# Weight units loaded as two halves, and intermediates of the up projection in other banks

### Which function is being tuned?

```
# first block, twice: conditioned norm, hx @ w_in, attention + pooling + convolution, @ w_out
# second block:
mod = silu(c) @ w_mod + b_mod                  # conditioning: sh1, sc1, g1, sh2, sc2, g2
h = rms_norm(x) * (1 + sc1) + sh1
q, k, v, u, gates = split(h @ w_in)            # attention and S5 scan, merged
x = x + g1 * (merged @ w_out)
h2 = rms_norm(x) * (1 + sc2) + sh2
up = causal_dwconv(h2 @ w_up, conv_w, conv_b)  # 3 taps
val, gt = split(up)
x = x + g2 * ((silu(gt) * val) @ w_down)
```

### What does the change do?

A unit is loaded by two transfers, one for each half of its columns, with a semaphore for each buffer and half. The transfer of a half is asked for when that half of the unit before it in the buffer has been subtracted. In the up projection the result of silu and the product are written to banks 4 and 5 of PSUM, no longer to SBUF. These banks held the conditioning row, which now lies in banks 6 and 7 in two passes of half its length; its weights are laid out for that, in 18 steps where there were 17. Some semaphores of the two attention stages are joined into one each.

```diff
-    raw_in = [sem("raw_in0"), sem("raw_in1")]
+    raw_in = [[sem(f"raw_in{slot}{half}") for half in "ab"] for slot in range(2)]
...
+        def raw_half(slot, half, weights):
+
+            part = slice(HALF * half, HALF * (half + 1))
+            sp.dma_start(RAW[slot][:, part], weights[:, part]).then_inc(raw_in[slot][half], 16)
...
             def two(i):
                 for s in range(2):
-                    sp.wait_ge(split_ready, 2 * (u0 - 1) + 4 * i + 2 * s)
-                    sp.dma_start(RAW[s][:], w[ds(first // 2 + i, 1), s].rearrange("a p n -> (a p) n")) \
-                        .then_inc(raw_in[s], 16)
+                    weights = w[ds(first // 2 + i, 1), s].rearrange("a p n -> (a p) n")
+                    for half in range(2):
+                        sp.wait_ge(split_ready, 2 * (u0 - 1) + 4 * i + 2 * s - 1 + half)
+                        raw_half(s, half, weights)
...
-            act.wait_ge(raw_in[slot], 16 * (u // 2 + 1) + 8 * per * i)
+            act.wait_ge(raw_in[slot][half], 16 * (u // 2 + 1) + 8 * per * i)
             run(WH[slot][:, part], RAW[slot][:, part], ACT.Copy).then_inc(high_ready, 1)
...
             act.wait_ge(sem("ffn_conv"), 2 * (2 * i + m) + 2)
-            run(FT[:, 2 * m + 1, :], FT[:, 2 * m + 1, :], ACT.Silu).then_inc(sem("ffn_silu"), 1)
+            run(BANK[4 + m][:, 0:T], FT[:, 2 * m + 1, :], ACT.Silu).then_inc(sem("ffn_silu"), 1)
             act.wait_ge(sem("ffn_prod"), 2 * i + m + 1)
-            run(tile(FH, 2 * i + m), FT[:, 4 + m, :], ACT.Copy).then_inc(sem("ffn_hi"), 1)
+            run(tile(FH, 2 * i + m), BANK[4 + m][:, T:T2], ACT.Copy).then_inc(sem("ffn_hi"), 1)
...
-            if e == 0:
-                row_vector("up", 0, 4, UNIT)
+            half, unit = e // 9, e % 9 - 1
+            if unit < 0:
+                row_vector("up", e, 6, HALF)
                 return
             place = row_landed("up", e)
-            row_sum(mod_col(175 + e, 2), place, place, 4, UNIT).then_inc(sem("row_used"), 1)
-            if e == 16:
-                row_bias(ROW_ALL["up"], 176, 16, 2, 3).then_inc(sem("row_out"), 1)
+            for r in range(2):
+                m = 2 * unit + r
+                weights = place[:, HALF * r:HALF * (r + 1)]
+                last = row_sum(mod_col(176 + m, 2) if half else ROW_PART[:, m:m + 1], weights, weights, 6, HALF)
+            last.then_inc(sem("row_used"), 1)
+            if e == 17:
+                row_bias(ROW_ALL["up"], 176, 16, 2, 3, 0).then_inc(sem("row_out"), 1)
...
-                    mul(FT[:, 4 + m, :], FT[:, 2 * m, :], FT[:, 2 * m + 1, :]).then_inc(sem("ffn_prod"), 1)
+                    mul(BANK[4 + m][:, T:T2], FT[:, 2 * m, :], BANK[4 + m][:, 0:T]).then_inc(sem("ffn_prod"), 1)
                     dve.wait_ge(sem("ffn_hi"), 2 * i + m + 1)
-                    sub(tile(FL, 2 * i + m), FT[:, 4 + m, :], tile(FH, 2 * i + m)).then_inc(sem("ffn_lo"), 1)
...
+                    sub(tile(FL, 2 * i + m), BANK[4 + m][:, T:T2], tile(FH, 2 * i + m)).then_inc(sem("ffn_lo"), 1)
```

More of the change, by code:

```diff
@@ L99, in lay_out @@
     out["w_rows"] = np.concatenate([rows_of(early, 0), rows_of(early, 1), rows_of(mods[96:128]),
-                                    rows_of(mods[128:144], 0), rows_of(mods[128:144], 1), rows_of(mods[176:192])])
+                                    rows_of(mods[128:144], 0), rows_of(mods[128:144], 1), rows_of(mods[176:192], 0), rows_of(mods[176:192], 1)])
     rows = rows_of(mods[80:96])
@@ L343, in build @@
     ROW_UP = [ROW_EXTRA[:]]
-    ROW_STAGES = {"in0": (ROW_IN0, 34), "out0": (ROW_OUT0, 34), "in1": (ROW_IN1, 33), "out1": (ROW_OUT1, 18), "up": (ROW_UP, 17)}
+    ROW_STAGES = {"in0": (ROW_IN0, 34), "out0": (ROW_OUT0, 34), "in1": (ROW_IN1, 33), "out1": (ROW_OUT1, 18), "up": (ROW_UP, 18)}
     ROW_FIRST, ROW_LANDED = {}, {}
@@ L457, in mod_load @@
                 .then_inc(sem(f"mod_in{s}"), 16)
+        def raw_half(slot, half, weights):
+            part = slice(HALF * half, HALF * (half + 1))
+            sp.dma_start(RAW[slot][:, part], weights[:, part]).then_inc(raw_in[slot][half], 16)
         def first_unit(n):
-            if n >= 2:
-                sp.wait_ge(split_ready, 2 * (n - 2) + 2)
-            sp.dma_start(RAW[n % 2][:], dram["w_in0"][n]).then_inc(raw_in[n % 2], 16)
+            for half in range(2):
+                if n >= 2:
+                    sp.wait_ge(split_ready, 2 * (n - 2) + half + 1)
+                raw_half(n % 2, half, dram["w_in0"][n])
         sp.dma_start(R2[:, 0:8192], dram["xin"]).then_inc(sem("x_in"), 16)
@@ L531, in row_up @@
         def row_up(e):
-            if e == 0:
-                row_cond("up", e, slice(2, 3))
+            if e % 9 == 0:
+                row_cond("up", e, slice(2, 3), e // 9)
             else:
-                row_load("up", e, dram["w_rows"][80 + e - 1])
+                row_load("up", e, dram["w_rows"][80 + 8 * (e // 9) + e % 9 - 1])
         row_in0(0)
@@ L546, in two @@
                 for s in range(2):
-                    sp.wait_ge(split_ready, 2 * (u0 - 1) + 4 * i + 2 * s)
-                    sp.dma_start(RAW[s][:], w[ds(first // 2 + i, 1), s].rearrange("a p n -> (a p) n")) \
-                        .then_inc(raw_in[s], 16)
+                    weights = w[ds(first // 2 + i, 1), s].rearrange("a p n -> (a p) n")
+                    for half in range(2):
+                        sp.wait_ge(split_ready, 2 * (u0 - 1) + 4 * i + 2 * s - 1 + half)
+                        raw_half(s, half, weights)
             def unit(i, t):
-                sp.wait_ge(split_ready, 2 * (u0 - 1) + 2 * t + 8 * i)
-                sp.dma_start(RAW[t % 2][:], w[ds(first // 2 + t // 2 + 2 * i, 1), t % 2].rearrange("a p n -> (a p) n")) \
-                    .then_inc(raw_in[t % 2], 16)
+                weights = w[ds(first // 2 + t // 2 + 2 * i, 1), t % 2].rearrange("a p n -> (a p) n")
+                for half in range(2):
+                    sp.wait_ge(split_ready, 2 * (u0 - 1) + 2 * t + 8 * i - 1 + half)
+                    raw_half(t % 2, half, weights)
             def one(n):
-                sp.wait_ge(split_ready, 2 * (u0 + n - 1))
-                sp.dma_start(RAW[n % 2][:], dram[name][n]).then_inc(raw_in[n % 2], 16)
+                for half in range(2):
+                    sp.wait_ge(split_ready, 2 * (u0 + n - 1) - 1 + half)
+                    raw_half(n % 2, half, dram[name][n])
             if name in ("w_in0", "w_in1"):
@@ L620, in stream @@
                         row_up(0)
-                    elif i % 2 and 5 <= i < 37:
+                    elif i % 2 and 5 <= i < 39:
                         row_up((i - 3) // 2)
@@ L638, in _ @@
                         mod_load(BUF_SSM[b], b, M_SSM + t)
-                    sp.wait_ge(split_ready, 2 * (u + 8 + t) + 2)
-                    sp.dma_start(RAW[t % 2][:], w[10 + t]).then_inc(raw_in[t % 2], 16)
+                    for half in range(2):
+                        sp.wait_ge(split_ready, 2 * (u + 8 + t) + 1 + half)
+                        raw_half(t % 2, half, w[10 + t])
                     j = t // 4
@@ L819, in pool_product @@
             u = U_IN[l] + POOL_
-            pe.wait_ge(raw_in[u % 2], 16 * (u // 2 + 1))
+            for half in range(2):
+                pe.wait_ge(raw_in[u % 2][half], 16 * (u // 2 + 1))
             pe.wait_ge(sem("cv_pool"), l + 1)
@@ L908, in attention @@
                     last = nc.tensor.transpose(BANK[6][:, P * c:P * (c + 1)], PP[g % 2][0][:, P * c:P * (c + 1)], IDENT)
-                last.then_inc(sem(nm + "_tr"), 1)
+                last.then_inc(sem("at_tr"), 1)
                 if g + 2 < steps:
@@ L939, in attention @@
                                             v[:, h, P * c:P * (c + 1)], start=c == 0, stop=c == nk // P - 1)
-                last.then_inc(sem(nm + "_pv"), 1)
+                last.then_inc(sem("at_pv"), 1)
             pe.wait_ge(sem(nm + "_exp"), steps)
@@ L1318, in exps @@
                 nk = jobs[g % J][1]
-                act.wait_ge(sem(nm + "_nb"), g + 1)
+                act.wait_ge(sem("at_nb"), 32 * l + g + 1)
                 b = g % 2
@@ L1326, in head_squares @@
             def head_squares(h):
-                act.wait_ge(sem(nm + "_pv"), J * (h + 1))
+                act.wait_ge(sem("at_pv"), 32 * l + J * (h + 1))
                 if h:
@@ L1386, in attention @@
                 h, s, nk = g // J, g % J, jobs[g % J][1]
-                act.wait_ge(sem(nm + "_tr"), g + 1)
+                act.wait_ge(sem("at_tr"), 32 * l + g + 1)
                 run(AT[g % 2][:, 0:nk], BANK[6][:, 0:nk], ACT.Copy).then_inc(sem(nm + "_at"), 1)
@@ L2081, in maxima @@
                 V.tensor_scalar(NB[:, 2 * b:2 * b + 2], MX[:, 2 * b:2 * b + 2], -0.125, None, ALU.mult) \
-                    .then_inc(sem(nm + "_nb"), 1)
+                    .then_inc(sem("at_nb"), 1)
             def head(h):
@@ L2615, in up_turn @@
                     dve.wait_ge(sem("ffn_silu"), 2 * i + m + 1)
```

(12 more changed lines are left out.)

### What did one profiled run look like?

The page is one execution under the profiler, slowest core; times in us unless marked ns, Lnnn a source line. Parts: engine busy times, 40 slices in busy tenths (PEclk is TensorE's granted clock), DMA queues, the critical chain, the costliest instruction groups (busy, mean ns, idle before and its releaser), DMA issues.

```text
span 3120.1 us, 50669 instructions
## 1 busy us (share of the span) xinstructions
PE 2952.9 (95%) x19441; PEld 2532.5 (81%) x19441; DVE 1696.7 (54%) x2723; ACT 1441.2 (46%) x2239; POOL 1809.5 (58%) x756
## 2 busy tenths in 40 slices
PE   6899999999899989999978999999998999999998
PEld 4688886777687978888767988899987888888887
DVE  2487973555423769158578786673625555553000
ACT  3222223566322522268546675575445555554333
POOL 1244443322333654455656555667786888888887
PEclk9899999999899999999988999999999999999999
DMA  9766322111665793233765775444554666655555
GB/s 371 313 256 273 143 96 81 68 68 62 260 253 213 306 396 123 83 124 122 282 230 208 263 265 205 144 151 160 176 202 166 238 229 234 225 200 183 194 190 186
DMA packets 89739, 619.50 MB, mean 199 GB/s; under 512 B 9936, under 2 KB 11264, under 8 KB 18304
## 3 DMA queue, kind: packets, MB, share of 16 engines
q1 hardware_dynamic: 88448, 612.36, 53.2%
q10 hardware_dynamic: 1152, 5.24, 0.5%
HBM read 615.44 MB, written 2.12 MB: 198 GB/s over the span
## 4 chain that ended last, share of the span: by engine, by line
issue 58%; POOL 41%; POOLq 1%; PE 0%; DVE 0%; DVEq 0%
POOL w_low L666 41%; POOLq L661 1%; POOLq L665 0%; POOLq L666 0%; PE bank L701 0%; PE bank L702 0%; DVE region L1853 0%; DVE region L1856 0%; DVEq L1853 0%; POOLq L2642 0%
## 5 line engine op out<-in xcount | busy, mean ns | idle before, releaser
L666 POOL TENSOR_TENSOR w_low<-raw,w_high 128x1024 fp32r<-128x1024 f32 x752 | 1809.3, 2424 | 1303.8 <-ACT w_high L1208 1301.9
L1208 ACT ACTIVATE w_high<-raw 128x1024 fp32r<-128x1024 f32 x752 | 783.1, 1055 | 976.6 <-PE bank L714 382.8
L712 PE MATMUL bank<-h,w_high 128*128 128x256 f32 (+1 forms) x2816 | 955.2, 339 | 18.7 <-POOL w_low L666 17.3
L713 PE MATMUL bank<-h,w_high 128*128 128x256 f32 (+1 forms) x2816 | 937.1, 333 | 0.0
L714 PE MATMUL bank<-h,w_low 128*128 128x256 f32 (+1 forms) x2816 | 937.0, 333 | 0.0
L712 PEld LDWEIGHTS bank<-h,w_high 128*128 128x128 f32 x2816 | 539.5, 192 | 99.4 <-issue 25.3
L701 PE MATMUL bank<-h,w_high 128*128 128x512 f32 x1664 | 594.7, 402 | 12.6 <-POOL w_low L666 8.1
L713 PEld LDWEIGHTS bank<-h,w_high 128*128 128x128 f32 x2816 | 539.7, 192 | 50.2 <-issue 0.7
L714 PEld LDWEIGHTS bank<-h,w_low 128*128 128x128 f32 x2816 | 538.9, 191 | 51.0
L702 PE MATMUL bank<-h,w_low 128*128 128x256 f32 x1664 | 468.4, 281 | 0.0
L701 PEld LDWEIGHTS bank<-h,w_high 128*128 128x128 f32 x1664 | 315.3, 190 | 96.7 <-POOL w_low L666 16.2
(11 more groups left out here) (256 smaller groups left out, 3494.4 us busy)
## 6 DMA issues: line engine op xcount, KB each, us to landing
raw<-in_w_in SPq DMA_DIRECT2D x172, 1024.0 KB, 4.8
raw<-in_w_up SPq DMA_DIRECT2D x88, 1024.0 KB, 4.7
region<-in_w_mods SPq DMA_DIRECT2D x76, 1024.0 KB, 6.1
region<-in_w_rows SPq DMA_DIRECT2D x55, 1024.0 KB, 7.9
raw<-in_w_out SPq DMA_DIRECT2D x48, 1024.0 KB, 4.8
raw<-in_w_down SPq DMA_DIRECT2D x48, 1024.0 KB, 4.7
row_extra<-in_w_rows SPq DMA_DIRECT2D x41, 1024.0 KB, 7.0
row_extra<-in_w_half_rows SPq DMA_DIRECT2D x22, 512.0 KB, 5.1
```

The lines of the kernel that those rows point to most:

```text
L666: nc.gpsimd.tensor_tensor(WL[s][:, part], RAW[s][:, part], WH[s][:, part], ALU.subtract) \
L712: nc.tensor.matmul(bank[:, 0:n], WH[slot][:, w], h, start=first and j == 0, stop=False)
L713: nc.tensor.matmul(bank[:, 0:n], WH[slot][:, w], l, start=False, stop=False)
L1208: return nc.scalar.activation(out, in_, func, **kw)
```

### What were the times without the change?

| what | value |
|---|---|
| time, median of 3 runs (lowest to highest) | 3117.34 us (3112.94 to 3127.66) |
| the profiled execution's own time | 3121.88 us |
| its span in the profile | 3120.1 us |
| PE (TensorE matmul) busy | 2952.9 us, 95% |
| POOL (GpSimd) busy | 1809.5 us, 58% |
| DVE (VectorE) busy | 1696.7 us, 54% |
| ACT (ScalarE) busy | 1441.2 us, 46% |
| a load of a unit, issue to landing, median | 4.7 to 4.8 us |

### What happened to the run time?

The changed kernel took 3077.63 us (median of 4 executions, 3073.73 to 3088.41), the kernel before 3119.98 us beside it (median of 4). The profiled execution of the change took 3088.41 us, the slowest of its four, so the two profiles differ by only 33.5 us (3120.1 to 3086.6 us of span).

A forecast was written before the change was run, and what follows sets the result against it. Only TensorE's waits for split weights were priced as recoverable; its other idle time was taken to stay. Banks 0, down projection 8, elsewhere 6: 3117 - 14 = 3103 us, range 3087 to 3118 us.

The forecast's parts named there:

- has other releasers and stays: Whole run: TensorE's idle time other than its waits for split weights was taken to stay, giving no gain.
- half loads close the gap in the down projection: Down projection: first half landing two to four us earlier mostly closes GpSimd's 34.9 us and TensorE's 8.5 us waits: 8 us.
- a quarter, 6 us, of the 27 us: Outside the down projection: half loads get a quarter of TensorE's 27 us of waits for split weights: 6 us.
- the moves into banks bring 0 us: Up projection: matmuls idle 5.1 us, only 0.7 us for split weights; the bank moves give the end 0 us.
- The product did become several times shorter: Up projection: the 1989 ns product should become several times shorter, but only ScalarE and VectorE wait for it.
- The strongest way to the other side: Conditioning-weight stages: slower half transfers land later, doubling the 27 us and losing the gain there: about 3140 us; no own chance.

### Why was the prediction wrong?

The main cause of the gain is the loading of weight units in halves: with silu, product and conditioning row left where they were in the kernel before, it measured 0.9874 and 0.9855 of the time before in two runs, the whole change 0.9869 and 0.9863. The direction and the mechanism were forecast; the size, 14 us, was a third of the 42 us measured.

The step that failed is the one that let the waits of TensorE's matmuls for split weights stand for everything that half loads could give: all other idle time of TensorE "has other releasers and stays", and its busy time was not in the sum at all. These waits fell by 15.0 us in the profile (35.5 to 20.5 us), just about the 14 us of the forecast, but the profile became 33.5 us shorter. The other 18.5 us were 10.5 us of idle time listed under other releasers or under none, and 8.0 us of busy time. About 4 us of the 33.5 us lie in the first stages and appear without half loads as well. In the kernel the work of ScalarE and of the sync engine stands in one order each, and an earlier load lets what stands behind it go earlier too (argued, not isolated).

A row that the forecast did not read lay nearer. Before each matmul its weights are loaded into TensorE, and these weight loads (PEld) have waits of their own. Before:

```profile
PEld bank L701 <- POOL w_low L666: 36.5, 57, 6.8
PEld bank L712 <- POOL w_low L666: 16.8, 8, 10.2
```

After:

```profile
PEld bank L722 <- POOL w_low L676: 10.9, 5, 7.8
PEld bank L711 <- POOL w_low L676: 6.4, 5, 3.6
```

They fell by 36.0 us, beside 33.5 us of span; with both halves asked for together by 21.4 us (19.8 us of span), with both copied together by 17.8 us (15.3 us of span). Over all seven profiles taken after the first, the fall of these waits misses the fall of the span by 0.4 to 7.7 us, that of the matmuls' waits by 13.7 to 28.2 us. That does not prove the path, and part of it may be chance.

- Forecast: half loads close the gap in the down projection, 8 us, as TensorE's listed waits for split weights there. Right in kind, mis-sized: in the change ScalarE's 157.6 us of waits for loads disappeared, and the stage became 11.7 us shorter. The stretch read for the forecast, 2860 to 3110 us, held 8.5 us of these waits; the whole stage held 9.7 us in 10.3 us of idle time, and 1.5 us of busy time went too. Before and after, over the whole run:

```profile
L701 PE MATMUL bank<-ffn,w_high 128*128 128x512 f32 x704 | 250.3, 399 | 10.3 <-POOL w_low L666 9.7
```

```profile
L711 PE MATMUL bank<-ffn,w_high 128*128 128x512 f32 x704 | 248.8, 399 | 0.0
```

- The stage was 11.7 to 14.0 us shorter in all six profiles with half loads (the change and the half loads alone, two each, and two kernels with a part of the change taken away), also where the first half was not asked for early or not copied by itself. These matmuls show 248.8 us and no idle time there as well: nothing was left to gain, so either part was enough.
- Forecast: a quarter, 6 us, of the 27 us of TensorE's waits outside the down projection, because the long ones looked like stage boundaries. These waits did fall by 6.5 us (27.0 to 20.5 us; by 5.3 us if all 9.7 us of the down projection are left out), but partly by luck: in the second layer of the first block, where units and conditioning weights share the queue, they fell from 22.2 to 13.3 us, and one of 5.2 us came new at the entry to the second block. The rows from 1000 to 1600 us, before and after:

```profile
PE bank L712 <- POOL w_low L666: 14.8, 6, 10.0
PE bank L701 <- POOL w_low L666: 7.4, 3, 6.4
```

```profile
PE bank L722 <- POOL w_low L676: 9.5, 3, 7.6
PE bank L711 <- POOL w_low L676: 3.8, 2, 3.3
```

- The time outside the down projection fell by 21.8 us (33.5 less 11.7), 10.9 us of it in that second layer. There, in 90 us of the kernel before and 85 us of the change, the transfers went from 366 to 389 GB/s and ScalarE's waits for units from 32.9 to 21.0 us. In a second profile of the change that layer gave 5.7 us, so its share is known to some microseconds only. The joined semaphores of the two attention stages, in the first block, were never run by themselves; they can have no part in the 11.7 us of the down projection, but a part in the first block is not excluded.
- Forecast: the moves into banks bring 0 us, as the matmuls had 5.1 us of idle time there. Right within this change: half loads with and without them measured the same. Wrong as a reading of the profile: in the kernel before, the moves alone gave 0.9958 (0.9944 to 0.9972), 13 us, nearly all in the up projection. There the matmuls went from a median of 395 ns with some of 504 ns to 391 ns for each. The half loads remove the long ones too (at most 404 ns in the change), so the two gains do not add. Most of the 13 us is a faster steady pace, whose cause is open: from 2450 to 2800 us the kernel before made 987 of these matmuls, the change 992 without breaks at the slower pace, the moves alone 1010.
- The product did become several times shorter, 1989 to 430 ns, with one input now in a bank. The Trainium skill, "SBUF — State Buffer", section "SBUF: two separate sides", says that a VectorE instruction with two inputs in SBUF and a GpSimd instruction that reads SBUF lock each other out for whole instructions; the trace agrees, as the product took 425 ns at the least and 2415 ns at the median (2450 to 2800 us, before), just the 2.4 us of a subtraction, and 430 ns on average once one input lay in a bank.
- The strongest way to the other side, that halves move fewer bytes per second and land later beside conditioning loads, shows itself when one part of the change is taken away. With both halves asked for only after the whole unit before was subtracted, the second layer became 7.1 us longer than before, and the kernel took 0.9928 of the time before; with each half copied only when both had landed, 13.3 us and 0.9973, both at 361 GB/s there (366 GB/s before). In the change itself it is overcome: the first half is asked for one subtraction earlier and copied when it lands.

One part stays open. The two profiles explain 33.5 of the 42 us. The profiled execution was the slowest of its four, and no execution of the change near 3075 us was profiled. The two steady paces of the matmuls, told below, are worth about 9 us over the up projection; the down projection ran at the slower one in every profile with half loads. They are not the whole spread: one execution of the half loads alone ran most of the up projection at the faster pace and took 3084.48 us, where the fastest beside it took 3069.05 us.

### What carries over to other kernels?

A buffer that passes through several engines can be handed back in the pieces in which they work: ask for each piece when it is free and consume it when it lands. Both ends have to be split; in a busy queue one of them alone lost most of the gain here (0.9928 and 0.9973 of the time before, where both gave 0.9869). When pricing such a change from a profile, take the listed waits of the last engine as a lower bound. For TensorE, read the waits of the weight loads beside those of the matmuls (here 53.3 and 35.5 us). And look at the spread of the durations: in the up projection of the kernel before, TensorE was busy for 349.9 of 350 us, and yet some matmuls of 512 columns took 504 ns where others took 391 ns; these were short waits that count as busy.

### What did the runs show of the hardware?

TensorE ran through the same matmuls at different steady paces while it waited for nothing and the granted clock was 1.00, the upper of its two levels, 2.4 GHz. Windows of the up projection (busy us and instruction counts of PE, PEld, DVE, ACT, POOL; granted clock, DMA share, GB/s), with silu, product and conditioning row in banks and whole units (the banks alone):

```profile
2500.00:2550.00 50.00, 50.00 (x290) 44.05 (x290) 21.10 (x45) 29.34 (x46) 42.34 (x19) 1.00 0.66 239
```

and with the change:

```profile
2500.00:2550.00 50.00, 50.00 (x285) 43.33 (x284) 21.63 (x47) 28.82 (x44) 42.88 (x19) 1.00 0.65 226
```

290 matmuls fit into 50 us, or 285. The pace is kept until a wait comes. In the up projection of the kernel before, which has 30 breaks of about a tenth of a microsecond from 2450 to 2800 us, the stretches between the breaks run at the one pace or the other. In the second run of the half loads alone, all 723 matmuls of 512 columns from 2450 to 2700 us took 390 to 392 ns; then TensorE waited 0.29 us once (timeline, start and duration in us):

```profile
2738.28 0.28 PE L712 MATMUL bank<-h,w_low 128*128 128x256 f32 x1
2738.85 0.51 PE L711 MATMUL bank<-h,w_high 128*128 128x512 f32 x1 [0.29 <-POOL w_low L676]
2739.19 0.28 PE L712 MATMUL bank<-h,w_low 128*128 128x256 f32 x1
```

and afterwards they took 395 to 404 ns (count, min/median/max in ns, 2750 to 2900 us):

```profile
L711 PE MATMUL bank<-h,w_high x225: 395/398/404, 2749.9 to 2829.0; 128*128 128x512 f32 x113
L711 PE MATMUL bank<-ffn,w_high x200: 395/398/404, 2829.4 to 2899.7; 128*128 128x512 f32 x100
```

Pairs of matmuls (one of 512 and one of 256 columns) start 0.3467 us apart at the one pace (mean over 2450 to 2800 us with the banks alone) and 0.3533 us at the other (the change). Over the 1408 pairs of the up projection the 6.6 ns are 9.3 us. The 704 pairs of the down projection ran at 0.3533 us in all six profiles with half loads, so a gain there was not seen. What makes a wait end in one pace or the other is open.
